# Decoder step: query and key columns reordered so that the rotary halves lie in separate tiles

**Profile.** One profiled execution on the slowest core, in us unless ns is written; L12 is line 12 of the kernel. 1 busy time (PEld: TensorE's weight loads), 2 busy tenths in 40 slices (PEclk: granted clock), 3 DMA queues, 4 the chain that ended last, 5 costly groups with the idle time before them and its releaser, 6 DMA issues.

```text
span 2202.9 us, 43408 instructions
## 1 busy us (share of the span) xinstructions
PE 2196.4 (100%) x18106; PEld 2166.7 (98%) x18106; DVE 1214.6 (55%) x1307; ACT 949.5 (43%) x1073; POOL 17.1 (1%) x20
## 2 busy tenths in 40 slices
PE   9999999999999999999999999999999999999999
PEld 9999999999999999999999889999999999999999
DVE  7777656555555555444566566555555555554443
ACT  7545345444343444443454435444343344433332
POOL 0000000000000000000000020000000000000000
PEclk9999999999999999999999999999999999999999
DMA  7754465656656565556665675565656656656654
GB/s 236 252 165 144 141 184 182 184 171 191 182 182 184 175 190 182 182 173 193 185 208 159 180 247 163 191 182 173 192 178 187 184 165 197 181 183 193 194 191 131
DMA packets 218202, 405.14 MB, mean 184 GB/s; under 512 B 15536, under 2 KB 29488, under 8 KB 217936
## 3 DMA queue, kind: packets, MB, share of 16 engines
q1 hardware_dynamic: 201952, 385.22, 57.1%
q10 hardware_dynamic: 16144, 18.38, 2.6%
HBM read 395.70 MB, written 9.93 MB: 184 GB/s over the span
## 4 chain that ended last, share of the span: by engine, by line
PE 95%; DVE 2%; DMA 1%; ACT 1%; issue 0%; ACTq 0%; SPq 0%
PE ps L561 61%; PE ps L567 30%; DMA raw<-in_w_in_even 1%; DVE wlo L445 1%; PE ps L911 0%; ACT whi L432 0%; PE ps L901 0%; PE ps L641 0%; PE ps L659 0%; PE ps L863 0%; PE ps L846 0%; PE ps L867 0%; PE ps L947 0%; PE ps L890 0%; PE ps L650 0%
## 5 line engine op out<-in xcount | busy, mean ns | idle before, releaser
L445 DVE TENSOR_TENSOR wlo<-raw,whi 128x1024 fp32r<-128x1024 f32 (+1 forms) x744 | 882.8, 1202 | 801.0 <-ACT whi L432 799.9
L432 ACT ACTIVATE whi<-raw 128x1024 fp32r<-128x1024 f32 (+1 forms) x744 | 762.1, 1038 | 891.6 <-PE ps L567 859.8
L561 PE MATMUL ps<-xh,whi 128*128 128x264 f32 x3904 | 797.4, 285 | 1.3 <-DVE qk L1416 1.3
L561 PE MATMUL ps<-xl,whi 128*128 128x264 f32 x3904 | 790.1, 283 | 0.0
L561 PEld LDWEIGHTS ps<-xh,whi 128*128 128x128 f32 x3904 | 600.3, 188 | 14.1 <-issue 11.3
L561 PEld LDWEIGHTS ps<-xl,whi 128*128 128x128 f32 x3904 | 599.6, 188 | 0.0
L567 PE MATMUL ps<-xh,wlo 128*128 128x264 f32 x3904 | 558.5, 283 | 0.0
L567 PEld LDWEIGHTS ps<-xh,wlo 128*128 128x128 f32 x3904 | 506.0, 189 | 0.0
L561 PE MATMUL ps<-hl,whi 128*128 128x264 f32 x1920 | 387.7, 283 | 0.0
L561 PE MATMUL ps<-hh,whi 128*128 128x264 f32 x1920 | 387.6, 283 | 0.0
L561 PEld LDWEIGHTS ps<-hh,whi 128*128 128x128 f32 x1920 | 294.3, 188 | 0.0
(11 more groups left out here) (230 smaller groups left out, 541.7 us busy)
## 6 DMA issues: line engine op xcount, KB each, us to landing
raw<-in_w_gate SPq DMA_DIRECT2D x176, 512.0 KB, 4.1
raw<-in_w_up SPq DMA_DIRECT2D x176, 512.0 KB, 4.3
raw<-in_w_down SPq DMA_DIRECT2D x176, 512.0 KB, 3.7
raw<-in_w_in_even SPq DMA_DIRECT2D x71, 512.0 KB, 4.4
raw<-in_w_in_odd SPq DMA_DIRECT2D x66, 512.0 KB, 3.9
raw<-in_w_out_odd SPq DMA_DIRECT2D x32, 512.0 KB, 4.4
raw<-in_w_out_even SPq DMA_DIRECT2D x16, 512.0 KB, 4.7
raw<-in_w_out_even SPq DMA_DIRECT2D x32, 256.0 KB, 4.1
```

The costliest lines, as they stand in the source:

```text
L432: ins = act.activation(dst, src, ACT.Copy)
L445: ins = dve.tensor_tensor(dst, src, hi.bitcast(F32), ALU.subtract)
L561: pe.matmul(ps[:, bank + t, 0:T], whi[:, s, c:c + P], r[k0 + kk], start=first and kk == 0 and m == 0, stop=False)
```

**Timings so far.**

- median of 3 runs: 2204.69 us (2204.25 to 2210.27)
- the profiled execution: 2205.02 us, span 2202.9 us
- busy TensorE products, weight loads: 2196.4 us, 2166.7 us
- busy VectorE, ScalarE, GpSimd: 1214.6 us, 949.5 us, 17.1 us
- granted TensorE clock, mean: 0.998 of full
- chain that ended last, by engine: PE 95%, VectorE 2%, DMA 1%, ScalarE 1%
- one undisturbed unit in the chain (24 products): 2.88 us

**Reference program.**

```python
def rope(x, pos):                      # HEAD_DIM = 64, half = 32
    ang = pos[:, None] * inv[None, :]
    x1, x2 = x32[..., :half], x32[..., half:]
    return jnp.concatenate([x1 * cos - x2 * sin, x2 * cos + x1 * sin], axis=-1)

def sink_attention(q, k, v, mask, sinks):
    s = jnp.einsum('...qhgd,...khd->...hgqk', q, k) * (HEAD_DIM ** -0.5)
    s = jnp.where(mask[..., None, None, :, :], s, NEG_INF)
    m = jnp.maximum(jnp.max(s, axis=-1, keepdims=True), sink)
    p = jnp.exp(s - m)
    p = p / (jnp.sum(p, axis=-1, keepdims=True) + jnp.exp(sink - m))
    return jnp.einsum('...hgqk,...khd->...qhgd', p, v)

def mixer_even(h, pos, ...):
    z = h @ w_in
    zq, zk, zv, zb, zc, zh = jnp.split(z, ...)
    q = rope(rms_norm(zq.reshape(B, T, 16, 64), q_gain), pos)
    k = rope(rms_norm(zk.reshape(B, T, 4, 64), k_gain), pos)
    ...
    y = jnp.concatenate([attn, zb * conv_y], axis=-1) @ w_out

def gla_recurrent(q, k, v, gk, s0):    # the 8 single tokens, 4 heads of 128 x 256
    def step(S, xs):
        S = jnp.exp(gt)[..., None] * S + kt[..., :, None] * vt[..., None, :]
        return S, jnp.einsum('bhd,bhde->bhe', qt, S)
```

**Change tried.** The host reorders the query and key columns of the even layer's input projection, so that a tile holds one half (32 rows) of four heads, and its partner tile the other halves. The rotation becomes four VectorE operations over pairs of tiles, with no product. The squares of two partner tiles are added before the block product, which is then needed once for two tiles. The prompt's scores are products of 32 rows in the four quarters of the rows, accumulated over the two halves. The single tokens' queries and probabilities become the stationary side (64 columns, mostly zeros, filled by GpSimd or VectorE), the caches the moving side; one transpose of the outputs follows. In the odd layer the GLA decode outputs of one token's four heads go to four column groups, and the ring of states has six buffers for four. Some steps move to other units.

TensorE (the long diff is cut to its core):

```diff
@@ -603,20 +625,13 @@
                 if q == 0:
                     pe.wait_ge(d_cst, 32)
                 if q:
-                    pe.wait_ge(rot_read, q)
+                    pe.wait_ge(qstd, q)
                 for t in range(n):
                     mm = pe.matmul(ps[:, qbank(q) + t, 0:T], blk, sq4[:, t, :], start=True, stop=True)
                 mm.then_inc(qss, 1)
 
-            def qk_rot(q, c0, n):
-
-                pe.wait_ge(qnorm, q + 1)
-                for t in range(n):
-                    mm = pe.matmul(ps[:, qbank(q) + t, 0:T], rot, qk[:, c0 + t, :], start=True, stop=True)
-                mm.then_inc(qrot, 1)
-
             def kv_T():
-                pe.wait_ge(rot_read, 3)
+                pe.wait_ge(qstd, 3)
                 pe.wait_ge(evac_g, G_EVEN + 3)
                 for q in range(2):
                     for p in range(2):
...
@@ -634,11 +649,12 @@
                 pe.wait_ge(qk_ready, 3)
                 if i:
                     pe.wait_ge(o_done, i)
-                for g in range(GRP):
-                    for h in range(2):
-                        rows = slice(HD * h, HD * (h + 1))
-                        out = psf[:, (4 + 2 * h) * 512 + g * nk:(4 + 2 * h) * 512 + (g + 1) * nk]
-                        mm = pe.matmul(out, qk[rows, 4 * p + g, q * P:(q + 1) * P], qk[rows, 8 + p, 0:nk], start=True, stop=True)
+                for m in range(2):
+                    for a in range(2):
+                        for j in range(NKV):
+                            rows = slice(32 * j, 32 * (j + 1))
+                            mm = pe.matmul(ps[:, 4 + j, m * nk:(m + 1) * nk], qk[rows, 4 * a + 2 * p + m, q * P:(q + 1) * P],
+                                           qk[rows, 8 + a, 0:nk], start=a == 0, stop=a == 1)
                 mm.then_inc(sc_done, 1)
 
             def probs_T(i):
...
@@ -653,51 +669,48 @@
             def attend(i):
                 q, p, nk = pair(i)
                 pe.wait_ge(pT_ok, 2 * i + 2)
-                for kb in range(nk // P):
-                    for h in range(2):
-                        kv = 2 * p + h
-                        mm = pe.matmul(ps[HD * h:HD * (h + 1), 4, :], vT[:, kb, kv * HD:(kv + 1) * HD], pT[:, h, kb, :],
-                                       start=kb == 0, stop=kb == nk // P - 1)
+                for h in range(2):
+                    cs = slice(2 * P * h, 2 * P * (h + 1))
+                    for kb in range(nk // P):
+                        for j in range(2):
+                            kv = 2 * h + j
+                            mm = pe.matmul(ps[HD * j:HD * (j + 1), 4, cs], vT[:, kb, kv * HD:(kv + 1) * HD],
+                                           pT[:, h, kb, 2 * P * j:2 * P * (j + 1)], start=kb == 0, stop=kb == nk // P - 1)
                 mm.then_inc(pv_done, 1)
-
-            def by_bc(flat):
-
-                return flat.rearrange("p (r c b) -> p r c b", r=2, c=8)
 
             def dec_scores():
 
                 pe.wait_ge(o_done, 4)
                 pe.wait_ge(d_kc, 16)
                 pe.wait_ge(qd_ok, 1)
+                pe.wait_ge(prod_ok, 1)
+                for b in range(NB):
+                    for p in range(2):
+                        pe.matmul(ps[HD * p:HD * (p + 1), 4, 0:P], qd[:, p, b * HD:(b + 1) * HD], kcT[:, 2 * b + p, :],
+                                  start=b == 0, stop=b == NB - 1)
                 for p in range(2):
-                    for b in range(NB):
-                        mm = pe.matmul(by_bc(ps[:, 4, 0:P])[:, :, 4 * p:4 * p + 4, b], kcT[:, 2 * b + p, :], qd[:, p, b, :, :],
-                                       start=True, stop=True)
+                    for a in range(2):
+                        mm = pe.matmul(ps[HD * p:HD * (p + 1), 4, P:P + 1], prod2[:, a, p, :], ones[:, 0:1], start=a == 0, stop=a == 1)
                 mm.then_inc(sS_done, 1)
-
-            def dec_rows():
-                pe.wait_ge(sT_ok, 1)
-                pe.wait_ge(prod_ok, 1)
-                pe.transpose(ps[:, 5, 0:P], sT[:, :], ident)
-                for r in (0, HD):
-                    mm = pe.matmul(ps[r:r + HD, 5, P:P + 1], prod[r:r + HD, :], ones[r:r + HD, 0:1], start=True, stop=True)
-                mm.then_inc(sR_done, 1)
 
             def dec_probs_T():
                 pe.wait_ge(pS_ok, 1)
                 pe.transpose(ps[:, 6, 0:P], pS[:, 0:P], ident)
-                pe.matmul(ps[:, 6, P:P + HD], blk, dg[:, :], start=True, stop=True).then_inc(pTS_ps, 1)
+                pe.matmul(ps[:, 5, P:P + HD], by_half, dg[:, :], start=True, stop=True).then_inc(pTS_ps, 1)
 
             def dec_attend():
 
-                pe.wait_ge(pTS_ok, 1)
+                pe.wait_ge(pd_ok, 1)
                 pe.wait_ge(d_even, 16 * 2)
-                for p in range(2):
-                    for b in range(NB):
-                        c = (p * NB + b) * 8
-                        mm = pe.matmul(ps[:, 7, c:c + 8].rearrange("p (r c) -> p r c", r=2), vc[:, b, p * P:(p + 1) * P],
-                                       by_bc(pTS[:, 0:P])[:, :, 4 * p:4 * p + 4, b], start=True, stop=True)
+                for b in range(NB):
+                    for p in range(2):
+                        mm = pe.matmul(ps[HD * p:HD * (p + 1), 7, 0:P], pd[:, p, b * HD:(b + 1) * HD], vc[:, b, p * P:(p + 1) * P],
+                                       start=b == 0, stop=b == NB - 1)
                 mm.then_inc(pvS, 1)
+
+            def dec_out_T():
+                pe.wait_ge(oR_ok, 1)
+                pe.transpose(ps[:, 5, 0:P], sT[:, :], ident).then_inc(oR_T, 1)
 
 
             for u in range(EVEN_GROUPS * IN_UNITS):
...
@@ -726,12 +737,12 @@
                     attend(i)
                 if u == 64:
                     dec_scores()
-                if u == 65:
-                    dec_rows()
+                if u == 66:
+                    dec_probs_T()
                 if u == 67:
-                    dec_probs_T()
+                    dec_attend()
                 if u == 68:
-                    dec_attend()
+                    dec_out_T()
 
 
             def out_proj(U, G, order, tiles, even):
...
@@ -891,15 +902,14 @@
                                    v3[:, h * GDV:(h + 1) * GDV], start=True, stop=True)
                 mm.then_inc(kv_o, 1)
 
-            def dec_out(q):
-                b, hp = divmod(q, 2)
-                pe.wait_ge(sg_ok, q + 1)
-                if q == 0:
+            def dec_out(b):
+
+                pe.wait_ge(sg_ok, 2 * b + 2)
+                if b == 0:
                     pe.wait_ge(go_ok, 4)
-                for k in range(2):
-                    h, r = 2 * hp + k, CH * k
-                    mm = pe.matmul(ps[r:r + 2 * NB, 7, 0:GDV], qz[:, h, 2 * NB * b:2 * NB * (b + 1)], sgl[:, q % 4, k, :],
-                                   start=q == 0, stop=q == 2 * NB - 1)
+                for h in range(GH):
+                    mm = pe.matmul(ps[32 * h:32 * h + NB, 7, 0:GDV], qz[:, h, NB * b:NB * (b + 1)], sgl(2 * b + h // 2)[:, h % 2, :],
+                                   start=b == 0, stop=b == NB - 1)
                 mm.then_inc(so_ps, 1)
 
             def pool_mix(c):
...
@@ -975,8 +985,8 @@
                             gla_out(h)
                     if 0 <= s - 40 < 16:
                         dec_outer(s - 40)
-                    if 0 <= s - 41 < 16:
-                        dec_out(s - 41)
+                    if s >= 42 and s % 2 == 0 and (s - 42) // 2 < NB:
+                        dec_out((s - 42) // 2)
                     if s in (60, 64):
                         out_T((s - 60) // 4)
                     for half in range(2):
```

ScalarE, loads of the GLA states:

```diff
@@ -1216,10 +1226,13 @@
 
             def dec_load(q):
                 b, hp = divmod(q, 2)
-                if q >= 4:
-                    act.wait_ge(d_gso[q % 4], 16 * (q // 4))
-                    act.wait_ge(so_ps, q - 3)
-                act.dma_start(sgl[:, q % 4, :, :], gla_in[:, b, 2 * hp:2 * hp + 2, :]).then_inc(d_gs[q % 4], 16)
+                if 4 <= q < SGL:
+                    act.wait_ge(dl_ps, 4)
+                    act.wait_ge(st_ok, 4)
+                if q >= SGL:
+                    act.wait_ge(d_gso[q % SGL], 16 * (q // SGL))
+                    act.wait_ge(so_ps, q // 2 - SGL // 2 + 1)
+                act.dma_start(sgl(q), gla_in[:, b, 2 * hp:2 * hp + 2, :]).then_inc(d_gs[q % SGL], 16)
 
             for q in range(4):
                 dec_load(q)
```

VectorE, GpSimd and the host:

```diff
@@ -1538,22 +1546,28 @@
                         dve.wait_ge(conv_h, h + 1)
                         dve.tensor_tensor(yl[:, 4 + 2 * h:6 + 2 * h, :, :], by_two(gbuf[:, :, :]),
                                           yh[:, 4 + 2 * h:6 + 2 * h, :, :].bitcast(F32), ALU.subtract).then_inc(conv_l, 1)
-                for q, (c0, n) in enumerate(((0, 4), (4, 4), (8, 2))):
-                    cs = slice(c0, c0 + n)
-                    gain = vec[:, V_Q:V_Q + 1] if q < 2 else vec[:, V_K:V_K + 1]
-                    if u == (11, 18, 26)[q]:
```

(154 more changed lines are left out.)

106 lines of the change are left out of this document (56 added, 50 removed).

**Outcome.** New time over old: 0.9911, so faster.

| | before | after |
|---|---|---|
| median | 2205.45 us | 2187.55 us (2186.03 to 2188.1) |
| ratio, 95% interval | | 0.9911 (0.9896 to 0.9927) |
| profiled execution, span | 2205.02 us, 2202.9 us | 2186.03 us, 2183.9 us |
| busy PE, DVE, ACT, POOL | 2196.4, 1214.6, 949.5, 17.1 us | 2175.9, 1211.3, 944.0, 24.3 us |
| chain that ended last: PE, DVE, ACT, DMA | 95, 2, 1, 1% | 98, 1, 1, 0% |

What follows compares the result with a forecast made beforehand. The prediction took TensorE, busy from end to end, to bound the kernel. Its terms, 7.4 + 3.0 + 4.5 + 1.5 - 1.9 = 14.5 us off 2204.7, gave 2190 us, range 2182 to 2199.

Steps and rivals of the forecast that it cites:

- TensorE's time counts directly: Whole kernel: TensorE is busy from end to end, so the microseconds of products removed and its starvation decide the time.
- The rotation and the sums: Even layer's first projection: rotation products removed, 5.0 us, and sums of squares halved from 4.9 to 2.4; 7.4 us less.
- The 1.5 us for VectorE's and ScalarE's relief: Between 60 and 80 us: roots for half as many tiles save about a microsecond in each of three rounds; 1.5 us less.
- The single tokens' batches: One-token scores and attention, 3.47 us each: 128 moving columns, two products side by side, 1.5 us less each, 3.0 together.
- The GLA decode outputs: Odd layer's decode part, 9.8 us: four heads side by side instead of two should halve it, 4.5 us less.
- The 1.9 us allowed for the scores in fourths of the rows: Prompt's scores: twice the products half as deep, four side by side, cost the same; 1.9 us more allowed for loads.
- the way to 2211 us: Fourths not side by side: scores grow fourfold, by 18 us, the 4.5 us are lost; about 2211 us; slower given 0.03.

**Why the prediction was right in its total and what its terms were.**

The forecast was 2190 us (2182 to 2199), by less TensorE work; the kernel measures 2187.55 us after 2205.45 us, ratio 0.9911 (0.9896 to 0.9927). The cause is that TensorE, which ends the kernel, has fewer microseconds to run, and fewer of them at half clock; of 19.0 us between the two profiled spans, 5.8 us are the GLA decode outputs, 6.2 us the single tokens' attention, 6.8 us the rotation and the sums of squares, and what was gained and lost in waits nearly cancels. A unit below is one of the kernel's 730 pieces of weights, nearly all of 24 products (units 0 to 71 make up the even layer's input projection), a visit a group of small products between two units. Point by point:

- **That TensorE's time counts directly held, except at one place.** With the decode outputs sent in sixteen visits again the kernel took 2193.6 us, 6.05 us more. With 15 products of the old rotation and sums put back on idle data, the span rose by 4.5 us of the 7.2 that they cost; 2.7 us fell into a wait.
- **The rotation and the sums were forecast at 7.4 us; the unit starts show 6.8 us gross,** with the slower unit behind each visit. Right in size.
- **The 1.5 us for VectorE's and ScalarE's relief are the step that failed: about -0.5 us came of it.** The forecast took 152 products between 60 and 80 us of the kernel before, where an undisturbed stretch holds 167, for starvation. TensorE waited there for 0.25 us at most: 16 of the 152 records are small products, eight of which put off the next unit by 1.59 and 1.84 us, where eight records of a unit take 0.96 us. The waits stood elsewhere. 1.4 us at unit 23 and 1.2 us at unit 54 (by ScalarE's new order) went, 2.6 us in all, but a wait of 3.1 us came at unit 17. The squares of two tiles are now added on VectorE ahead of the product. With the products out, TensorE came to unit 17 while VectorE was still behind: unit 15's products ended at 54.5 us, and VectorE began to evacuate them at 57.7 us, after the rotation's four operations. The forecast looked for relief and did not ask what TensorE would meet earlier. The wait is not a matter of one badly placed product: with that product and what hangs on it two units later, the kernel took 2192.8 us, 5.2 us more, and TensorE waited 7.2 us behind unit 23 instead. A further 0.96 us ahead of unit 10 cannot be put down to the change, as executions with the same program up to there differ by 1.0 us.
- **The single tokens' batches were forecast at 3.0 us less; their own time fell by that (3.47 to 1.90 us, twice), but the gain was 6.2 us.** The missed half is the clock. Before, TensorE sent 32 records of 8 columns in 3.47 us, and behind each batch the granted clock fell from 2.4 to 1.2 GHz for most of a unit: the units there took 4.90 and 4.54 us at a mean granted 0.65 and 0.62. With the same batches moving 128 columns the batch took 3.57 us, the clock stayed at 1.00 and the units took 3.38 and 2.96 us. So the clock cost 1.5 and 1.6 us, and the change removed it as a side effect of moving 128 columns, which the forecast did not count on. The Trainium skill's "TensorE: Matmul & The Clock Gate" (section "What's actually happening") says that the throttled state is the default and that activity releases it. These traces fit that: the clock fell behind the batches that moved 8 columns and stayed up behind those that moved 128, though TensorE read as 100% busy in both.
- **The GLA decode outputs were forecast at 4.5 us, about half of their 9.8 us, and gave 5.8 us.** A visit costs about 0.55 us in the chain with two heads or with four; the group fell from 9.8 to 4.9 us. The unit behind a visit is some 0.2 us longer as well, and there are eight fewer: that was left out of the sum.
- **The 1.9 us allowed for the scores in fourths of the rows were not needed.** Twice the products, four side by side, cost 4.0 us as before, and the first block's shorter ones 2.3 us as before. That the fourths would run one after the other, the way to 2211 us, did not happen. The Trainium skill's "TensorEngine Tiling (Array Packing)" (section "Theoretical Speedup") gives up to four times for 32 rows or columns against twice for 64; the traces agree, in rows by 64 records in the 4.0 us that held 32, in columns by four heads in the 0.55 us that held two.

The terms' misses (+3.2 us for the clock, +1.3 us for the visits, +1.9 us for the scores; -0.6 us in the products, -2.0 us in the waits; +1.0 us of chance ahead of unit 10) come to 4.8 us, near the 4.5 us by which the spans' 19.0 exceed the forecast's 14.5. That the total came so near is in part luck: terms missed by 3.2 us one way and by 2.0 us the other.

Open: the medians differ by 17.9 us and the profiled spans by 19.0. The profiled execution of the kernel after kept its clock behind the wait at unit 17 (mean granted clock of the run 1.000, span 2183.9 us). Its other three runs have 0.999 and spans of 2185.4 to 2185.9 us, so they lost clock somewhere; that it was there is likely, as one execution with the same wait lost it there (4.64 us for 3.08 in the unit behind), but none of the three was profiled.

**To carry to other kernels.**

Where TensorE ends the kernel, price a small product by its visit: what it takes in the chain, plus what the unit behind it loses, in length and in granted clock; a batch that moves few columns can make the unit behind it half as long again (here 4.54 us for 2.96). Make the small operand the stationary one and let the wide one move, and fill row and column groups until they are all used. Then ask what the earlier TensorE will meet: products taken out ahead of a point where VectorE sets the pace only turn into a wait there (here 2.7 us of 7.2). And before a low count of products is read as starvation, look for longer products in the stretch.

**What the runs showed of the hardware.**

- The granted clock fell to half behind 3.47 us of products with 8 moving columns, though TensorE showed no idle time (0.65 and 0.62 over the units behind); with 128 columns in 3.57 us it did not (1.00).
- Behind a wait of 3.1 us it fell in one execution (0.63) and not in another (1.00) with the same program up to there: 1.6 us between runs that the program does not explain.
- 128 moving columns behind a full 128x128 weight load cost 3.57 us for 32 records, 8 columns 3.47 us: the columns were nearly free.
